# Prompt attention masks: added in PSUM by VectorE, or by identity products on TensorE

### What is the reference?

```python
    ms = spos[:, :, None] <= qpos[None, None, None, :, None]
    ss = jnp.einsum('bqghd,bgqsd->bghqs', q, ksel).astype(jnp.float32) * scale
    psel = jax.nn.softmax(jnp.where(ms, ss, NEG), axis=-1)
...
    dpos = qpos[:, None] - wpos[None, :]
    mw = (dpos >= 0) & (dpos < WINDOW) & (wpos[None, :] >= 0)
    sw = jnp.einsum('bqghd,bsgd->bghqs', q, kw).astype(jnp.float32) * scale
    pw = jax.nn.softmax(jnp.where(mw, sw, NEG), axis=-1)
```

### Which lines change?

The products of a bf16 identity with the causal and the window's lower mask are taken out of the scores of L and W units. VectorE instead adds the f32 mask to the 128 masked columns of the score banks before it takes the maximum: one addition of 2 x 128 columns in a narrow unit, one for each group in a wide L unit, two for each group in a wide W unit. The last addition before each maximum signals a semaphore on which VectorE itself waits (`link`). In a wide unit group 0 was released after the second part of both groups and its own mask products; now it is released after its own second part. The compressed branch keeps its mask product.

```diff
                     if not wide(x):
                         for gg in range(G):
-                            part(gg, 0, n)
+                            mm = part(gg, 0, n, stop=True)
+                    else:
                         for gg in range(G):
-                            mm = mask(t[:, 512 * gg + n - P:512 * gg + n], causb[:])
-                    else:
-                        low = kind == "W"
+                            part(gg, 0, 512, stop=True)
                         for gg in range(G):
-                            part(gg, 0, 512, stop=not low)
-                        for gg in range(G):
-                            part(gg, 512, n)
-                        for gg in range(G):
-                            if low:
-                                mask(sc[gg][:, 0:P], winb[:])
-                            mm = mask(sc[gg][:, n - P:n], causb[:])
+                            mm = part(gg, 512, n, stop=True)
                             if gg == 0:
                                 mm.then_inc(s_sc, 1)
                 mm.then_inc(s_sc, 1)
...
                 elif not wide(x):
+                    last_tile = t[:].rearrange("p (g n) -> p g n", g=G)[:, :, width(kind, qt) - P:width(kind, qt)]
+                    link(nc.vector.tensor_tensor(last_tile, last_tile, B[:, at["causal"]].unsqueeze(1).broadcast_to([P, G, P]), ALU.add))
                     ins = red(nm[:, r, 0:2], t[:].rearrange("p (g n) -> p g n", g=G)[:, :, 0:width(kind, qt)])
                 else:
+                    def masked(g):
+                        n = width(kind, qt)
+                        if kind == "W":
+                            nc.vector.tensor_tensor(sc[g][:, 0:P], sc[g][:, 0:P], B[:, at["winlow"]], ALU.add)
+                        link(nc.vector.tensor_tensor(sc[g][:, n - P:n], sc[g][:, n - P:n], B[:, at["causal"]], ALU.add))
+
+                    masked(0)
                     red(nm[:, r, 0:1], sc[0][:, 0:width(kind, qt)]).then_inc(s_nm, 1)
                     dve.wait_ge(s_sc, ex_by[x])
+                    masked(1)
                     ins = red(nm[:, r, 1:2], sc[1][:, 0:width(kind, qt)])
                 ins.then_inc(s_nm, 1)
```

### What did one profiled run look like?

How to read it: one execution, slowest core, us unless ns; L and a number is a source line. 1 busy time by engine, 2 the same in 40 slices (tenths; PEclk the granted TensorE clock), 3 DMA queues, 4 the chain that set the end, 5 groups by cost and what they waited for, 6 DMA issues and landing times.

```text
span 2503.4 us, 69434 instructions
## 1 busy us (share of the span) xinstructions
PE 2441.4 (98%) x30564; PEld 2071.1 (83%) x30564; DVE 935.1 (37%) x2584; ACT 628.7 (25%) x1636; POOL 484.7 (19%) x475
## 2 busy tenths in 40 slices
PE   9999999989999999999999999999999999999997
PEld 4555568756666545999999999999999999999995
DVE  2132255377675444253233233233232322332323
ACT  1112131267665234111111111111111111111110
POOL 0000021100000213123213213222222232232322
PEclk9999999999999999999999999999999999999999
DMA  6000063150002733979879879889989889899996
GB/s 220 14 26 15 24 184 98 45 189 1 2 1 77 203 116 134 354 241 308 310 265 312 308 275 311 313 275 315 317 278 322 311 286 315 301 318 311 298 324 243
DMA packets 271005, 535.65 MB, mean 214 GB/s; under 512 B 31503, under 2 KB 82935, under 8 KB 270620
## 3 DMA queue, kind: packets, MB, share of 16 engines
q1 hardware_dynamic: 226652, 474.88, 53.1%
q0 software_dynamic: 33664, 48.71, 8.6%
q10 hardware_dynamic: 10384, 7.58, 1.1%
HBM read 492.75 MB, written 43.48 MB: 214 GB/s over the span
## 4 chain that ended last, share of the span: by engine, by line
PE 62%; DMA 1%; issue 1%; DVE 1%; POOL 0%; ACT 0%; SPq 0%; POOLq 0%; DVEq 0%; ACTq 0%
PE first_out L2514 38%; PE eo L2514 19%; PE eo L2359 2%; PE first_out L2359 2%; DMA cache_rows<-summed_rows 1%; PE first_out L2437 0%; DMA out_xp<-w_up 0%; DMA summed_rows<-window_rows,row_index_cur 0%; POOL summed_rows L2296 0%; PE etp L2383 0%; PE erp L2405 0%; SPq L2265 0%; ACT hT_e L2580 0%; PE erp L2397 0%; PE rankp L2433 0%
## 5 line engine op out<-in xcount | busy, mean ns | idle before, releaser
L2514 PE MATMUL first_out<-rg_oret,cache_rows 128*64 128x128 f32 (+27 forms) x8192 | 496.6, 283 | 0.0
L2514 PE MATMUL first_out<-rg_oret,w_up 128*64 128x128 f32 (+27 forms) x8192 | 496.3, 283 | 0.0
L2514 PEld LDWEIGHTS first_out<-rg_oret,cache_rows 128*64 128x64 f32 x8192 | 489.9, 137 | 2.6 <-DVE rg_oret L2857 0.8
L2514 PEld LDWEIGHTS first_out<-rg_oret,w_up 128*64 128x64 f32 x8192 | 490.0, 137 | 1.7
L2514 PE MATMUL eo<-rg_oret,mixT 128*64 128x128 f32 (+27 forms) x7936 | 484.7, 284 | 0.0
L2514 PEld LDWEIGHTS eo<-rg_oret,mixT 128*64 128x64 f32 x7936 | 475.4, 137 | 4.8 <-DVE rg_oret L2884 2.2
L2296 POOL DMA_INDIRECT summed_rows<-window_rows,row_index_cur x149 | 235.4, 1580 | 1014.9 <-ACT window_rows L2633 979.0
L2879 DVE TENSOR_SCALAR window_rows<-first_out,b_up_cur 128x128 f32<-128x128 f32 (+27 forms) x256 | 93.3, 365 | 893.3 <-PE first_out L2514 892.9
L370 PE MATMUL zp<-w_in,xnT 128*128 128x512 f32 (+3 forms) x816 | 299.8, 522 | 0.9 <-DMA w_in<-in_w_in 0.5
L2647 ACT ACTIVATE window_rows<-window_rows 128x128 f32<-128x128 f32 (+27 forms) x256 | 82.1, 321 | 830.2 <-DVE window_rows L2879 830.2
L370 PEld LDWEIGHTS zp<-w_in,xnT 128*128 128x128 f32 x816 | 146.4, 190 | 132.5 <-issue 114.8
(11 more groups left out here) (566 smaller groups left out, 2070.1 us busy)
## 6 DMA issues: line engine op xcount, KB each, us to landing
cache_rows<-in_w_up SPq DMA_DIRECT2D x64, 2048.0 KB
w_up<-in_w_up SPq DMA_DIRECT2D x64, 2048.0 KB, 14.1
mixT<-in_w_down SPq DMA_DIRECT2D x64, 2048.0 KB, 9.0
w_in<-in_w_in SPq DMA_DIRECT2D x3, 2048.0 KB, 12.1
x<-in_x_prompt SPq DMA_DIRECT2D x8, 512.0 KB, 3.8
w_up<-in_x_prompt SPq DMA_DIRECT2D x8, 512.0 KB, 3.7
summed_rows<-window_rows SPq DMA_DIRECT2D x8, 512.0 KB, 2.7
h_rows<-h SPq DMA_DIRECT2D x8, 512.0 KB, 3.6
```

Of the source, the lines that this page charges most:

```text
L2514: mm = nc.tensor.matmul(out[own], weights[:, own], rows_in, start=start, stop=stop)
```

### How long did it take before?

| | |
|---|---|
| median of 3 runs | 2506.93 us (2504.3 to 2509.38) |
| profiled execution, its own time | 2505.09 us |
| span of that execution | 2503.4 us |
| busy over the span | TensorE 98%, VectorE 37%, ScalarE 25%, GpSimd 19% |
| 560 to 590 us (narrow units): busy of 30.00 us | TensorE 29.59, VectorE 23.40, ScalarE 22.96 |
| 700 to 750 us (wide units): busy of 50.00 us | TensorE 44.91, VectorE 34.52, ScalarE 32.43 |
| granted TensorE clock in both stretches | 1.00 |

### Did it help?

The kernel now needs 1.1% more time.

| | before | after |
|---|---|---|
| median | 2507.47 us (4 runs) | 2533.02 us (4 runs, 2531.41 to 2539.89) |
| ratio, 95% interval | | 1.0110 (1.0097 to 1.0123): slower by 1.1% |
| profiled execution: its own time, span | 2505.09, 2503.4 us | 2532.56, 2530.9 us |

The change costs 25.5 us by the medians and 27.5 us between the two profiled executions. Where they arise is read from VectorE's copies of the finished outputs of query tiles, one for each tile; that of tile 3 stands soon after the last narrow unit, that of tile 7 ends the prompt stage. The first fence is the timeline of the kernel before, the second that of the changed one (start us, us, engine, instruction).

A forecast was written before the change was run, and what follows sets the result against it. The prediction took a loop across TensorE, VectorE and ScalarE, no engine full alone, to bound the late prompt tiles. Wide units +20 us and narrow units +3 us on 2507 gave 2530 us, range 2510 to 2547.

The forecast's parts named there:

- closed loop: Late prompt tiles: scores fill both banks, so TensorE scores, VectorE maxima, ScalarE exponentials and VectorE scaling wait in turn; no engine full.
- The durations: VectorE additions ahead of each maximum: 1.04 ns a column plus 0.16 us, so 0.29 us for 128 columns, 0.42 for 256.
- The wide units: Late tiles of the prompt stage: 29 us of additions, nearly all in the loop, some 9 us given back: +20 us.
- the earlier release of group 0: Wide units: gives back 0.5 us in half of the diagonal units, 0.3 us in window units, some 9 us together.
- The narrow units: Prompt stage units whose two banks alternate, TensorE nearly full: only +3 us, net of the products saved there.
- The way to the other side: Prompt stage: TensorE sets the pace throughout, additions hide in VectorE's idle time, 9 us come off: 2498 us; faster 8%.
- 9 us of products: Mask products removed from TensorE in the prompt stage: 160 at about 0.05 us each, put at 9 us in all.
- Downstream: After the prompt stage: nothing later takes the delay back, as the next stages wait for the outputs.

### Why was the prediction right?

The forecast was 2530 us (2510 to 2547), slower; 2533.0 us was measured, against 2507.5 us before (+25.5 us).

**The main cause.** In the late query tiles one unit of scores fills all banks, so scores, maxima, exponentials and scaling form a closed loop, and the change puts VectorE's mask additions in it, ahead of each maximum. That makes 18.7 of the 24.8 us which the prompt stage became longer between the two profiled executions. Three runs show the cause. With the same number of additions made in the same units, but after the maxima, where VectorE waits for the exponentials, the wide part of the stage (from the output copy of query tile 3 to that of tile 7, with 30 of the 32 such units) kept its 181.6 us and the kernel took 2508.6 us, 1.0014 (0.9999 to 1.0028) of the kernel before. With the additions in their place and the products kept, that part took 204.8 us, 23.2 us more, and when they were cut from 128 to 16 columns it fell by 11.0 us, as their busy time did by 11.2; the other 12.2 us stayed with those short additions, which still last 0.18 us each. One turn of the loop, in the first window unit of query tile 7, went from 4.45 to 5.24 us with the change and stayed at 4.45 us with the additions behind the maxima.

**The durations.** 0.29 us for 128 columns and 0.42 us for 256 had been drawn from rows of 504 and 1024 columns; the trace has 291 to 293 and 428 ns. The Trainium skill, "VectorE: DVE Perf Modes", section "The TRN2 errata", has (N + 151) / 0.96 ns for a float32 addition, checked there at 512 and 2048 columns; an estimate from it for 128 and 256 columns is 291 and 424 ns, and the trace agrees within 1%. The same section's table has 120 + N cycles from PSUM to SBUF, by estimate 258 ns for 128 columns; the additions here go from PSUM to PSUM, and the measured 291 to 293 ns decide.

**The wide units.** Predicted for the 32 units of query tiles 4 to 7: 29 us of additions, 9 us given back by the earlier release of group 0, +20 us. Measured over 30 of them: +23.2 us of additions and 4.5 us given back, +18.7 us. Both terms were too large, and that the errors cancelled is luck. In the additions the forecast left out that a window unit's two start 0.20 us apart: with 0.33 us for a single addition ahead of a maximum and 0.53 us for a pair, 16 x 0.66 + 16 x 1.06 = 27.5 us. Of the other 4.3 us, 0.66 + 1.06 = 1.7 us belong to the two units outside the part measured; what hid the remaining 2.6 us was not isolated. The gain of the earlier release had been guessed at 0.5 us for half of the causal (diagonal) units and 0.3 us for window units; with masks neither multiplied nor added, and group 0 released early, the wide part was 4.45 us shorter, and that holds the products as well as the release.

**The narrow units.** Predicted: +3 us net of 13.4 us of additions, since in query tiles 0 to 3 consecutive units alternate between banks. Measured: the stage up to the copy of tile 3 grew by 6.0 us, but with the narrow units left as they were and only the later units changed it grew by 2.4 us already: 1.0 us with the first two wide units, which run ahead of that copy, and 1.5 us where the granted clock was 0.88 against 1.00. So the narrow units' own share is 125.6 - 122.0 = 3.6 us by these two executions, near the forecast. By the whole time it is more: that kernel took 2525.4 us, 7.7 us less than the changed one, of which the stage shows 4.1 us. Between these two figures it stays open, and which wait takes up the rest of the additions was not isolated.

**The way to the other side.** The strongest case for a faster kernel held that TensorE sets the pace, so that the additions hide and 9 us of products come off. (The forecast's own 160 products at 0.05 us are 8 us; the ninth is a slip.) Without masks of either kind and with the early release the stage was 6.3 us shorter than before: the products with the late release were worth about that much, but the additions, 23.2 + 6.6 = 29.8 us, took nearly five times as much.

**Downstream.** That nothing later takes the delay back was right: the two profiled executions differ by 27.5 us, of which 24.8 us arose in the stage, 0.35 us ahead of it and 2.4 us behind it.

### What carries over to other kernels?

Before moving work to an engine with a low busy share, ask which of its idle times ends in the loop that sets the pace: in the wide units 27.4 us of VectorE work were free in the wait behind the maxima, and 28 us ahead of them cost 23. A small product appended to matmuls that run anyway can be far cheaper than an elementwise instruction: here 160 of them, with the later release of one group, were worth about 6 us of the stage, 128 additions some 30. A loop's turn, read off two traces from one instruction to its next occurrence (4.45 against 5.24 us), shows this where busy shares do not.

### What did the runs show of the hardware?

Two additions of 128 columns with no wait between them start 0.20 us apart (769.62 and 769.82) though each is recorded with 0.29 to 0.30 us; the maximum that waits for the second one's signal starts 0.33 us after it (770.15). So a group with two additions paid 0.53 us, not 0.6. With additions of 16 columns the pair starts 0.09 us apart and the maximum 0.21 us after the second (762.63, 762.72 and 762.93 in the kernel with such additions).

The granted clock of TensorE fell in places of the prompt stage where it had not before. These are windows of the changed kernel:

```profile
700.00:750.00 50.00, 41.12 (x374) 28.37 (x371) 37.19 (x74) 30.46 (x69) 0.00 (x0) 1.00 0.00 1
750.00:787.00 37.00, 30.36 (x263) 21.20 (x262) 27.43 (x51) 22.36 (x49) 0.00 (x0) 0.95 0.01 1
787.00:815.00 28.00, 22.96 (x197) 15.44 (x198) 20.07 (x40) 16.93 (x35) 0.00 (x0) 0.94 0.22 75
```

A mean of 0.95 over 37 us means that some 10% of it, 3.7 us, ran at 1.2 GHz and the rest at 2.4; the window before it had TensorE busy for 41.12 of 50 us, against 44.91 in the kernel before, whose clock stayed at 1.00 from 700 to 787 us. At half speed those 3.7 us lose at most 1.9 us of TensorE's work, and by the same reckoning the window after it (0.94 over 28 us, so 3.4 us at 1.2 GHz) at most 1.7 us. So the falls of the clock are at most 3.6 of the 18.7 us in the wide part. The kernel changed in wide units alone runs the same instructions there with one such fall in place of two (0.91 from 760 to 780 us, 1.00 in the rest of the wide part), and its wide part is 0.5 us shorter: by these two executions one fall costs about 0.5 us, well under the bound.
